# Where the second convolution channel of a head runs: heads 0, 5, 6, 7 or heads 1, 2, 4, 5

### What does this kernel compute?

```python
h = rms_norm(x, norm_in_w) @ w_in                  # D_MODEL 1024
u, v, g, z, xbc, dt_raw = split(h)                 # 1024 x 4, 1536, 16 columns
# branch A: spatial gating over chunks of 128 positions, 8 heads of 128 channels
vn = layer_norm(v)
a_out = u * (w_mask[head] @ vn + bias) * silu(g)
# branch B: Mamba-2 SSD
xbc = silu(causal_conv(xbc, 4 taps) + b)           # 12 slices of 128 channels
dt = softplus(dt_raw + dt_bias)
y = ssd_scan(x, dt, -exp(a_log), B, C, h0) + x * d_skip
b_out = rms_norm(y * silu(z), norm_w)
y = rms_norm(x_in + concat(a_out, b_out) @ w_out, norm_f_w)
```

### What does the change do?

From block 1 on, the twelve channels of a block are dealt out to the heads by another list: two each in heads 1, 2, 4 and 5, one each in heads 0, 3, 6 and 7. In block 0 the list is the old one. The v tiles stay in heads 1 to 4 (from block 1 on). All five engines' loops take the same list. The stores of the decay rows (`sp_ag`) are issued in head 5 and no longer in head 7, in all blocks.

```diff
-        XS = [[0, 1], [2], [3], [4], [5], [6, 7], [8, 9], [10, 11]]
+        XS0 = [[0, 1], [2], [3], [4], [5], [6, 7], [8, 9], [10, 11]]
+        XS1 = [[0], [1, 2], [3, 4], [5], [6, 7], [8, 9], [10], [11]]
+
+        def chs(m, h):
+
+            return XS0[h] if m == 0 else XS1[h]
...
-                    block(Wx, CO[XS[h][0]], ld_wx[CO[XS[h][0]] // 2], x_full)
+                    block(Wx, CO[chs(m, h)[0]], ld_wx[CO[chs(m, h)[0]] // 2], x_full)
...
-                    if len(XS[h]) == 2:
-                        block(Wx, CO[XS[h][1]], ld_wx[CO[XS[h][1]] // 2], x_full)
+                    if len(chs(m, h)) == 2:
+                        block(Wx, CO[chs(m, h)[1]], ld_wx[CO[chs(m, h)[1]] // 2], x_full)
...
-                    conv(XS[h][0])
+                    conv(chs(m, h)[0])
...
-                    if len(XS[h]) == 2:
-                        conv(XS[h][1])
+                    if len(chs(m, h)) == 2:
+                        conv(chs(m, h)[1])
...
-                    if h == 7:
+                    if h == 5:
                         sp_ag(m)
```

More of the change, by code:

```diff
@@ L589, in ring_uses @@
                 for h in range(8):
-                    for j, p in enumerate(XS[h]):
+                    for j, p in enumerate(chs(m, h)):
                         yield xraw_ready, 12 * m + p + 1
@@ L780, in conv_in @@
                 def conv_in(h, j):
-                    p = XS[h][j]
+                    p = chs(m, h)[j]
                     c = CO[p]
@@ L806, in act_project @@
                 for h in range(8):
-                    p1 = XS[h][0]
+                    p1 = chs(m, h)[0]
                     conv_in(h, 0)
@@ L1272, in sp_project @@
                         st_a(m - 1, 7)
-                    if 12 * m + XS[h][0] > 1:
-                        st_c(12 * m + XS[h][0] - 2)
+                    if 12 * m + chs(m, h)[0] > 1:
+                        st_c(12 * m + chs(m, h)[0] - 2)
                     if m == 0 and h == 1:
@@ L1314, in sp_project @@
                         st_a(m, h - 1)
-                    if len(XS[h]) == 2 and 12 * m + XS[h][0] > 0:
-                        st_c(12 * m + XS[h][0] - 1)
+                    if len(chs(m, h)) == 2 and 12 * m + chs(m, h)[0] > 0:
+                        st_c(12 * m + chs(m, h)[0] - 1)
                     if m == 8 and h in (3, 5):
```

### What did one profiled run look like?

How to read it: one execution, slowest core, us unless ns; L and a number is a source line. 1 busy time by engine, 2 the same in 40 slices (tenths; PEclk the granted TensorE clock), 3 DMA queues, 4 the chain that set the end, 5 groups by cost and what they waited for, 6 DMA issues and landing times.

```text
span 1222.6 us, 23531 instructions; the slowest of 8 cores (1210.9 to 1222.6 us)
## 1 busy us (share of the span) xinstructions
PE 1125.6 (92%) x7008; PEld 572.2 (47%) x7008; DVE 869.9 (71%) x1355; ACT 721.2 (59%) x1268; POOL 444.5 (36%) x352
## 2 busy tenths in 40 slices
PE   4958999999999999999988889999999999999996
PEld 3423444444444444444455444555555555555553
DVE  2464787878878797868785468666666666667884
ACT  5344565647373645536363545777777777777763
POOL 4302321324232331323434344444444444444453
PEclk9979999999999999999998969999999999999999
DMA  9999454445546453524643787666656566555634
GB/s 242 159 192 174 137 138 152 117 151 130 170 106 176 128 145 123 134 92 101 189 89 121 187 251 154 183 147 176 176 146 177 157 184 155 169 155 166 182 122 156
DMA packets 215162, 189.78 MB, mean 155 GB/s; under 512 B 87481, under 2 KB 189453, under 8 KB 212830
## 3 DMA queue, kind: packets, MB, share of 16 engines
q1 hardware_dynamic: 198030, 171.49, 49.6%
q0 software_dynamic: 17008, 16.78, 9.3%
HBM read 114.54 MB, written 70.41 MB: 151 GB/s over the span
## 4 chain that ended last, share of the span: by engine, by line
PE 68%; DVE 9%; ACT 8%; issue 8%; DMA 4%; SPq 1%; DVEq 0%; ACTq 0%; POOL 0%; POOLq 0%
PE R L658 17%; PE MO L1562 10%; PE MO L1571 9%; PE R L1455 8%; DVE acc L969 5%; PE R L629 5%; PE R L630 4%; PE R L1476 3%; PE R L1507 2%; PE R L1521 2%; ACT raw L796 2%; DMA XF<-xp 2%; PE R L1488 2%; PE R L670 1%; ACT actb L804 1%
## 5 line engine op out<-in xcount | busy, mean ns | idle before, releaser
L969 DVE SCALAR_TENSOR_TENSOR acc<-raw,cst,acc 128x512 f32<-128x512 bf16 (+1 forms) x324 | 278.7, 865 | 72.0 <-ACT raw L796 31.2
L1104 POOL TENSOR_TENSOR aTr<-mx,ug 128x512 bf16<-128x512 f32 (+1 forms) x72 | 86.8, 1206 | 317.4 <-DVE mx L1009 317.2
L658 PE MATMUL R<-xT,Wx 128*128 128x512 bf16 (+1 forms) x864 | 194.1, 373 | 8.0 <-ACT raw L796 6.6
L1853 POOL TENSOR_TENSOR XR<-XR,nf_bc 128x1024 f32<-128x1024 f32 x34 | 80.0, 2353 | 271.6 <-ACT XR L1671 271.6
L658 PE MATMUL R<-xT,Wg 128*128 128x512 bf16 (+1 forms) x576 | 130.2, 369 | 10.4 <-DVE ug L1002 7.1
L658 PE MATMUL R<-xT,Wu 128*128 128x512 bf16 (+1 forms) x576 | 129.2, 367 | 10.9 <-DVE ug L1002 10.9
L1562 PE MATMUL MO<-Wo,aT 128*128 128x512 bf16 x544 | 131.4, 385 | 0.2 <-DVE XR L1750 0.2
L788 ACT ACTIVATE acc<-R,cst 128x512 f32<-128x512 f32 (+1 forms) x108 | 81.2, 751 | 78.3 <-PE R L658 74.9
L658 PEld LDWEIGHTS R<-xT,Wx 128*128 128x128 bf16 x864 | 80.8, 99 | 93.8 <-issue 17.0
L1571 PE MATMUL MO<-Wo,bT 128*128 128x512 bf16 x544 | 123.4, 379 | 0.6 <-DVE XR L1743 0.6
L769 ACT COPY VS<-R 128x1024 f32<-128x1024 f32 x34 | 34.2, 1013 | 143.4 <-PE R L630 143.4
(11 more groups left out here) (254 smaller groups left out, 1966.8 us busy)
## 6 DMA issues: line engine op xcount, KB each, us to landing
XF<-xp SPq DMA_DIRECT2D x32, 512.0 KB, 4.9
XR<-xp SPq DMA_DIRECT2D x32, 512.0 KB, 4.2
yp<-XR SPq DMA_DIRECT2D x32, 512.0 KB, 2.8
actd<-actb SPq DMA_DIRECT2D x96, 128.0 KB, 2.1
aT<-atd SPq DMA_DIRECT2D x17, 512.0 KB, 5.1
xtd<-xT SPq DMA_DIRECT2D x8, 1024.0 KB, 7.3
atd<-aTr SPq DMA_DIRECT2D x64, 128.0 KB, 4.1
xT<-xtd SPq DMA_DIRECT2D x8, 1024.0 KB, 5.8
```

Source lines behind the costliest of these rows:

```text
L658: ins = nc.tensor.matmul(P[:, 0:T], lhsT=W[:, kk, c * 128:(c + 1) * 128], rhs=X[:, kk, 0:T], start=(kk == 0), stop=(kk == 7))
L969: ins = nc.vector.scalar_tensor_tensor(out=A, in0=src, scalar=cwb[:, p, k:k + 1], in1=A, op0=ALU.mult, op1=ALU.add)
L1104: aT_ready.inc(nc.gpsimd.tensor_tensor(out=aTr[h % 4][:, 0:T], in0=mx[:, h % 2, 0:T], in1=ug[h % 2][:, 0:T], op=ALU.mult))
L1853: fin_ready.inc(nc.gpsimd.tensor_tensor(out=XR[(t - 2) % 3][:], in0=XR[(t - 2) % 3][:], in1=nf_bc[:], op=ALU.mult))
```

### How fast was the old version?

| | us |
|---|---|
| median of 3 runs | 1224.74 (1224.08 to 1338.14) |
| span of the profiled execution, slowest of 8 cores | 1222.6 (cores: 1210.9 to 1222.6) |
| TensorE busy | 1125.6 (92%) |
| VectorE busy | 869.9 (71%) |
| ScalarE busy | 721.2 (59%) |
| GpSimd busy | 444.5 (36%) |

### Did it help?

Change in run time: -1.0%.

| | us |
|---|---|
| before, median of 4 runs | 1225.62 |
| after, median of 4 runs | 1213.38 (1211.17 at the lowest) |
| ratio after to before | 0.9895, 95% interval 0.9879 to 0.9911 |
| span of the profiled execution after, slowest of 8 cores | 1211.8 (cores: 1198.8 to 1211.8) |
| TensorE, VectorE, ScalarE busy in it | 1121.9, 873.2, 721.8 |

A forecast was written before the change was run, and what follows sets the result against it. TensorE was taken as nearly the first phase's bound. Waits of 16 to 24 us in seven full blocks, one or two more in the half block, about two thirds recovered (13 us), gave 1211 us, range 1203 to 1228.

The forecast's parts named there:

- What waited: Heads 5, 6, 7 and 0 (two channels, no v): TensorE waits 2.3 to 3.4 us a block because VectorE's ug ends last.
- How much of it comes back: Seven full blocks hold 16 to 24 us of TensorE waits; about two thirds was counted on, 13 us.
- The reason given for the remaining third: Head 6: the cluster of small ScalarE operations stays there, where TensorE is now quicker; so only about two thirds, 13 us.
- Moving the decay stores earlier costs and gives nothing: Decay stores of each block: issuing them earlier was put at no cost and no gain.
- The way to a slower kernel: Three full v heads: VectorE, late by half a conv (1.35 us) in each, holds up TensorE; 28 us lost, 1240 us.
- The half block one or two more: Half block: it holds one or two us of waits on top of the 16 to 24 us in seven full blocks.

### Why was the prediction right in the time, and where three of its steps were wrong?

The forecast was 1211 us with a range of 1203 to 1228; the kernel takes 1213.4 us against 1225.6 before, ratio 0.9895 (0.9879 to 0.9911). The main cause of the gain is that the second channel's three VectorE operations left heads in which TensorE waited for VectorE: leaving out one of the three where they stood, and nothing else, gave the same 1213.3 us. With the list of channels alone, however, the kernel took 1231.7 us, outside the range; it gained only because the six small stores of the decay rows had also been moved out from in front of a load. The forecast put that move at nothing, so that the time came out right is in part luck.

**What waited, right.** The forecast said that TensorE waits 2.3 to 3.4 us in each full block, in the heads with two convolution channels and no v tile (5, 6, 7, 0), because VectorE is late there, and that VectorE has time to spare in the heads with a v tile. With the old list and one VectorE operation fewer in each second channel of heads 0, 5, 6, 7 (3.6 us a block) the kernel took 1213.3 us (ratio 0.9914); with the same 3.6 us taken out of heads 1 to 4 it took 1223.1 us (1.0003). Taking 2.6 us a block of table loads from ScalarE at that place gave 1225.4 us (1.0005). So the cause of the gain is in which heads VectorE's conv (the three operations of a channel) stands, and not how much VectorE has to do in all. The change also moved ScalarE's three passes for the channel; they were not tried by themselves, but the first of these kernels left them where they were and has the whole gain. The block became 1.90 us shorter (68.89 to 66.99), and VectorE's idle time in front of the v statistics fell from 32.4 to 11.3 us.

**How much of it comes back, right in size.** Two thirds of the waits of seven blocks was the forecast, 13 us. TensorE's idle time in two stretches of 100 us fell from 3.85 and 2.85 us to 0.97 and 1.25, by two thirds, and seven blocks at 1.90 us are 13.3 us. The reason given for the remaining third, that ScalarE's small operations stay in head 6 where TensorE is now quicker, agrees with the chain after, where they and two table loads of 1.28 us stand between TensorE's pieces; what taking them out would give there wasn't tried.

**"Moving the decay stores earlier costs and gives nothing", wrong.** Without that move the new list made the kernel slower: 1231.7 us, ratio 1.005 (1.0034 to 1.0065). The move is what turned a loss of 0.5% into a gain of 1%. By itself, with the old list, it gave nothing (1223.9 us, 0.9998). The step gave no reason, and put at nothing a term that depends on what stands behind the stores in the queue that issues them. SyncE issues in the order of its program; six small stores in head 7 take it 4.7 us, and behind them comes the transposing load of the next block's input, which takes 8 us to land and is needed by the v tile of head 1. Before, that load landed 0.5 us ahead of its first matmul in the block that was read. With the new list TensorE comes to that matmul 1.6 us sooner, and the six stores stand behind head 7's last channel store and no longer ahead of it, which issues the load 1.8 us later. With the stores in the old place TensorE waited for the load up to 5.7 us a block (14.8 us in 460 on the slowest core), and behind a wait of 3.2 us it ran some 4 us at a granted clock of 0.57. With the stores issued behind the load instead of ahead of it the time was 1213.8 us (0.9903), the same as with the stores two heads earlier, so it is the order in the queue, and neither the stores' traffic nor the time at which their rows land. The Trainium skill, page "DMA: Bandwidth & Descriptors", section "Anatomy of one DMA — SWDGE (gpsimd) path", says that "any semaphore wait happens on the issuing sequencer before dispatch". The trace agrees for SyncE's queue: with the stores back in head 7 the load was issued at 371.00 us, behind a wait for ScalarE's `actb` (364.26 to 364.89) and the issues after it.

**The way to a slower kernel, wrong.** The forecast's strongest way to the other side was VectorE falling behind in the three full v heads, 1240 us. In the trace after, TensorE waits for `ug` nowhere from 100 to 560 us, and 5.9 us in all for `mx` (VectorE's step behind the mixing matmuls), in head 0 in the blocks that were read. The loss that was really near, 1231.7 us, came through a queue that the forecast did not look at.

**"The half block one or two more", wrong.** The lead of 12.6 us at the head of the half block fell to 6.2 us at the first z matmul (11.7 and 7.1 us at equal work), mainly because TensorE now waits 11.1 us for the z weights (it waited 3.7 us for another load there). GpSimd issues that 2 MB load in head 6 of the block before, 9 us earlier than before the change, but TensorE comes to it some 14 us earlier, and the load takes 23.6 us to land where it took 18.4. With the load issued two heads earlier the new list took 1203.6 us (0.9826) and the old one 1219.2 us (0.9958): the two kernels are then 15.6 us apart and not 12.2, which puts what the wait took back at about 3 us, a size that the intervals of the ratios do not settle. Behind this point the lead grew from 6.2 to 10.8 us; nobody forecast that and no run explains it. So the sum of 13 us and the 12.2 us measured agree better than the steps do: 13.3 us from the blocks, then a loss and a gain that were both missing from the sum.

### What carries over to other kernels?

Put a second piece of work of a late engine where that engine waits for something long, not where the other engine's turn is shortest; the proof that it is placement and not load is to take the same amount of work away in both places. When a stretch becomes shorter, look through every in-order queue whose transfers are needed behind it, and read how much each had to spare (issue, plus time to land, against the first use): here 0.5 us. Keep small stores that nobody waits for from standing right in front of a load that somebody does: behind it or two heads earlier the kernel took the same time here (1213.8 and 1213.4 us).

### What did the runs show of the hardware?

- Six small stores (8 and 32 KB) occupied SyncE for 4.7 us in a row; five of the issues took 0.42 to 0.59 us, one 1.99 us.
- The transposing load of 512 rows held SyncE for 5.24 us before, 6.68 us after and 5.64 us with the stores behind it, in the blocks shown, so everything behind it in the queue was issued that much later. It landed 8.1 and 8.8 us after its start there; from 200 to 520 us, over before, after and the list alone, it held SyncE for 4.2 to 7.0 us and landed after 6.3 to 10.0 us.
- A wait of 3.2 us of TensorE in the middle of a dense phase was followed by about 4 us at a granted clock of 0.57, so that wait cost an estimated 1.7 us more than its length. Behind one of 1.8 us the clock stayed at 1.00.
- The 2 MB load of the z weights, issued by GpSimd, took 18.4 us in one kernel and 23.6 us in the other, with a 1 MB load of `xT` in flight beside it in both.
